# A three-block transformer kernel: the up projection of two layers from an unnormed operand, with the norm's root applied to its output banks

## The chip, the cores and the metric

The kernel runs on one core of one Trainium2 chip. The metric is the device time of one execution in microseconds, the median of three runs. TensorE is the matmul engine (PE in the rows, its weight loads PEld), VectorE is DVE, ScalarE is ACT, GpSimd is POOL, SyncE is SP and issues the DMAs.

## What is computed

The reference is a first transformer block followed by two layers of a second block. The change touches the two layers only, between the memory attention and the feed-forward part:

```python
h = rms_norm_2(x, mem_pre_g[l])
x = x + rms_norm_2(memory_cross_attention(h, mem_n, mem_w_q[l], mem_w_kv[l], mem_w_o[l]), mem_post_g[l])
h = rms_norm_2(x, ffn_pre_g[l])
x = x + rms_norm_2(conv_ffn_2(h, ffn_w_up[l], ffn_conv_w[l], ffn_conv_b[l], ffn_w_down[l]), ffn_post_g[l])
```

`rms_norm_2(x, g)` is x times one over the root of the mean of its squares (one number for each token), times the weights g (one for each feature). `conv_ffn_2` multiplies by `w_up`, runs a three-tap convolution along the tokens, gates gelu of one half with the other half, and multiplies by `w_down`. There are 512 tokens, 1024 features and 2816 gated features. All is in fp32.

## The kernel before

Activations lie with features on the partitions: `xT` is 8 tiles (KT = 8) of 128 features by 512 tokens. A product in fp32 is made of three passes over a split operand: upper half of the weights times upper half of the activations, and the two mixed products. Weights arrive in slabs of 16 blocks of 128x128 in a ring of four (`ring`); for each slab ScalarE writes the upper halves (`ring_hi`, two places, L231, the step called rounding) and VectorE the lower halves in place (`ring_lo`, L238, called halving). TensorE waits for the halving (`slab_split`) and tells by `slab_begun` that it has gone on to a slab, which releases the rounding of the next but one and the load of a later one.

`project` computes the memory output projection, 8 output tiles in 8 banks. Each tile's squares go to ScalarE (`post.square`) and are added on VectorE (`post.add_square`); TensorE sums them over the features with a matmul by ones (L767, L770), and ScalarE makes the root with Ln and Exp (`root_of_mean`, L561, L563). Then `PostNorm.vector` multiplies each tile by gain and root into `raw` (L813) and adds it to `xT`, on VectorE (L818) or, for tiles 0, 3 and 6, on GpSimd (L827). ScalarE squares the new tiles (L800), TensorE sums these (`next_sums`, L778), and ScalarE makes the second root, that of the next norm. There the stage ends; a stage is a `Block`, which every engine leaves together (L337).

`ffn` starts with `Norms` in the form `given`: VectorE multiplies `xT` by weights and root into `hT` (L687), ScalarE takes the upper half (L651), VectorE and GpSimd in turn the lower halves (L700, L709). The up projection makes 22 pairs of output tiles (a gate tile and an up tile), one slab of weights for each. Pairs 0 and 1 are made together (`two_pairs`, L1439 to L1441): k = 0 to 4 for all four banks, then the rest bank by bank. Pair n stands in banks 2(n % 4) and 2(n % 4) + 1. Pairs 2 to 5 are written out and the rest run in a loop (L1423 to L1427). For each pair ScalarE makes the center tap with the bias (`centers`, L1487), VectorE adds the two other taps from the banks (`taps`, L1534) and thereby frees the banks (`banks_free`), ScalarE applies gelu (L1492) and GpSimd gates (L1558). ScalarE and VectorE run `loop`, whose order is written out:

```python
for j in range(rest):
    if split and j != 1:
        split(eng, first_slab + max(j + 1, 2))
    body(j, j)
```

Here `split` is rounding or halving of a slab and `body` is `centers` or `taps`. So the third slab comes ahead of body 0, the fourth ahead of body 2, behind bodies 0 and 1, the fifth ahead of body 3. The down projection (`down`) starts with the gated tiles 0 and 1 while the last taps run, and goes on with tile 2, whose weights begin the second slab of the down projection; that slab is rounded behind the last gelu and the upper half of tile 2.

Of the kernel before, what the change touches and what calls it, by code (L numbers as in the profile page):

```python
# [19 lines left out]
F32 = mybir.dt.float32  # L20
F32R = mybir.dt.float32r
I32 = mybir.dt.int32
ALU = mybir.AluOpType
# [5 lines left out]
KT = D // P  # L29
# [65 lines left out]
PER_LAYER = {'params_loaded_2': 16, 'square_ready_2': 29, 'square_summed_2': 5, 'scale_ready_2': 5, 'normed_2': 40, 'upper_ready_2': 16, 'lower_ready_2': 8, 'lower_by_pool_2': 8, 'low_normed_2': 5, 'operand_rounded_2': 43, 'rotated_2': 13, 'by_sin_2': 13, 'centered_2': 1, 'sgu_square_ready_2': 1, 'var_ready_2': 1, 'rstd_ready_2': 1, 'gate_ready_2': 1, 'chunks_mixed_2': 1, 'lam_dots_2': 1, 'lam_exp_2': 1, 'tile_done_2': 72, 'out_by_act_2': 36, 'out_by_dve_2': 12, 'scored_2': 58, 'max_ready_2': 72, 'exp_done_2': 72, 'inverse_ready_2': 40, 'probs_ready_2': 72, 'turned0_2': 51, 'turned1_2': 40, 'probs_out0_2': 56, 'probs_out1_2': 34, 'summed_2': 13, 'sum_read_2': 20, 'first_out_2': 3, 'squares_added_2': 18, 'added_by_pool_2': 6, 'added_by_dve_2': 18, 'next_square_ready_2': 24, 'next_square_summed_2': 24, 'next_scale_ready_2': 3, 'memory_loaded_2': 16, 'operand_split_2': 38, 'scaled_2': 3, 'staged_2': 4, 'pair_done_2': 22, 'center_ready_2': 22, 'banks_free_2': 26, 'acted_2': 22, 'gated_2': 24, 'operand_used_2': 22}  # L95
# [26 lines left out]
def build_program(nc, stream, xT_in, ctxT_in, memT_in, pos_in, const_in, axial_in, par1_in, par2_in, out):  # L122
    stack = ExitStack()
    with stack:
# [440 lines left out]
        class Norms:  # L565
# [137 lines left out]
            halfway_scalar = halfway_vector = between_scalar = between_vector = None  # L703

# [18 lines left out]
        class PostNorm:  # L723

            def __init__(self, gain, raw, squares, scales, by_pool=True):
# [12 lines left out]
                self.next_square_ready = Signal("next_square_ready", KT)  # L740
                self.next_square_summed = Signal("next_square_summed", KT)
                self.scale_ready = Signal("scale_ready", 1)
                self.next_scale_ready = Signal("next_scale_ready", 1)
# [80 lines left out]
            def gpsimd(self, pool):  # L824
                for n in self.pool_tiles:
                    pool.wait_ge(self.normed.sem, self.normed.at(n + 1))
                    nc.gpsimd.tensor_tensor(xT[:, n, :], xT[:, n, :], self.raw[:, n, :], ALU.add)\  # L827
                        .then_inc(self.added_by_pool.sem, 1)

# [515 lines left out]
        def ffn(name, at, h, conv_w, conv_b, func, on_first, gated, work, norm, at_down, x, early, read_outs=(), post=None, sync=None):  # L1345


            EARLY = 2
# [65 lines left out]
            def tensor(pe):  # L1414
                def products(n, j):
# [3 lines left out]
                    for s in range(2):  # L1419
                        for k in range(KT):  # L1420
# [9 lines left out]
                def two_pairs():  # L1430

                    ws.first_two(pe, first_slab)
                    pe.wait_ge(banks_free.sem, banks_free.at(2))
# [11 lines left out]
                    for k in range(TOGETHER):  # L1445
# [10 lines left out]
                norm.sums(pe, range(1))  # L1456
                two_pairs()
                for j in range(2, rest):
                    products(j, j)
# [6 lines left out]
            def scalar(act):  # L1466
# [14 lines left out]
                def centers(n, j):  # L1481
                    act.wait_ge(pair_done.sem, pair_done.at(n + 1))
# [13 lines left out]
                norm.halfway_scalar = lambda act: ws.round_second(act, first_slab + 1)  # L1496
                norm.scalar(act)
# [16 lines left out]
            def vector(dve):  # L1514

                nc.vector.memset(small[:, 255:256], 0.0).then_inc(banks_free.sem, per_turn)
# [10 lines left out]
                def taps(n, j):  # L1527
                    dve.wait_ge(center_ready.sem, center_ready.at(n + 1))
                    out_ap = pair(j)
# [10 lines left out]
                norm.halfway_vector = lambda dve: ws.halve_to(dve, first_slab + 1, ws.limit)  # L1540
                norm.vector(dve)
# [40 lines left out]
        def project(name, at, x, post):  # L1582
# [4 lines left out]
            def tensor(pe):  # L1587
# [8 lines left out]
                post.next_sums(pe)  # L1596

            def scalar(act):
# [3 lines left out]
                for n in range(KT):  # L1602
                    ws.round_to(act, (at + n * KT + KT - 1) // SLAB + 1, ws.limit)
                    post.square(act, n)
                post.rms(act)
                ws.round_second(act, (at + KT * KT) // SLAB + 1)
                post.next_squares(act)
                post.next_rms(act)

            def vector(dve):  # L1610
# [10 lines left out]
                post.vector(dve, (at + KT * KT) // SLAB + 1)  # L1621

            stage(name, tensor=tensor, scalar=scalar, vector=vector, gpsimd=post.gpsimd)
# [1168 lines left out]
        def layer_body(l):  # L2792
# [244 lines left out]
            def post(gain):  # L3037
                return PostNorm(lambda n: p2(gain, 1, n), raw, squares2, scales2)
# [7 lines left out]
            with ExitStack() as here:  # L3046
# [11 lines left out]
                with ExitStack() as a:  # L3058
# [9 lines left out]
                                          for e in range(2)]) for tb in range(TB)] for t in range(2)]  # L3068
# [5 lines left out]
            project("mem_out", B2_AT["mo"], Split(h_hi, mix_lo, mix), post("mem_post"))  # L3074
# [3 lines left out]
                    lambda h: Norms([one_norm("x", lambda t: xT[:, t, :], lambda t: p2("ffn_pre", 1, t), lambda t: hT[:, t, :],  # L3078
                                              end=("split", split_hi, split_lo, None))], squares2, scales2, splits=[(h, 0)],
                                    given=True),  # L3080
# [221 lines left out]
```

## Time and profile before

| | us |
|---|---|
| median of 3 runs | 3143.72 (3142.65 to 3145.45) |
| the profiled execution's own time | 3145.32 |
| span of the profiled execution | 3143.5 |
| TensorE busy | 2919.3 (93%) |
| TensorE weight loads busy | 2286.3 (73%) |
| VectorE busy | 1541.7 (49%) |
| ScalarE busy | 1222.5 (39%) |
| GpSimd busy | 329.3 (10%) |

The span is the time from the first to the last instruction of one profiled execution. Shares of busy time are means over all stages. A row of the timeline has the start, the duration, the engine, the line, the operation, output and inputs, how many instructions are merged in it (x2), and in brackets how long the engine was idle before and what ended that. Matmuls overlap: one of 512 columns shows 0.39 us, and the next one starts about 0.23 us after it.

### The profile page before, as it was taken

To read this page: it belongs to the slowest core of one execution; us is meant where nothing else is said; L and a number is where in the kernel's file an instruction comes from. 1 tells how busy PE (TensorE), PEld (TensorE's weight loads), DVE (VectorE), ACT (ScalarE), POOL (GpSimd) and SP (SyncE) were. 2 spreads that over 40 slices of the span, in tenths; PEclk is the share of its full clock that TensorE was granted. 3 is DMA by queue.
4 is the path that set the end of the run, shared out by engine and by line. 5 is a ranking of instruction groups with operands and counts; after the bars stand their busy time and mean duration, and the time that the engine had idled before them with its cause. 6 is when DMAs were issued, how large, how long until landed. Compare 5 with 4: busy or idle time off the path is not lost. (4 is left out here: it accounts for less than half of the span.)

```text
span 3143.5 us, 38727 instructions
## 1 busy us (share of the span) xinstructions
PE 2919.3 (93%) x14576; PEld 2286.3 (73%) x14576; DVE 1541.7 (49%) x2161; ACT 1222.5 (39%) x1821; POOL 329.3 (10%) x286
## 2 busy tenths in 40 slices
PE   6989887999989999899899989999899899899998
PEld 2879765688768888586587768887676577678875
DVE  3357246555544443456753455443465663444433
ACT  3752424532233332334543343333424552333333
POOL 0010004500001100003000121100104001011100
PEclk8999998999999999999899999999899899999999
DMA  6100210044422222120032112222120131122222
GB/s 236 67 28 1 87 54 1 2 164 161 157 74 101 93 94 94 63 81 28 28 108 94 54 69 105 94 103 81 68 76 6 41 134 54 54 94 94 99 102 89
DMA packets 43552, 254.04 MB, mean 81 GB/s; under 512 B 4608, under 2 KB 6784, under 8 KB 15872
## 3 DMA queue, kind: packets, MB, share of 16 engines
q1 hardware_dynamic: 43392, 251.87, 22.5%
q8 instruction: 105, 1.72, 0.2%
q14 instruction: 55, 0.45, 0.0%
HBM read 249.75 MB, written 2.10 MB: 80 GB/s over the span
## 5 line engine op out<-in xcount | busy, mean ns | idle before, releaser
L238 DVE TENSOR_TENSOR ring_lo<-ring,ring_hi 128x2048 fp32r<-128x2048 f32 x201 | 460.8, 2292 | 815.2 <-ACT ring_hi L231 814.9
L289 PE MATMUL bank<-h_hi,ring_hi 128*128 128x512 f32 x1360 | 545.9, 401 | 18.4 <-DVE ring_lo L238 7.5
L231 ACT ACTIVATE ring_hi<-ring 128x2048 fp32r<-128x2048 f32 x201 | 383.7, 1909 | 453.9 <-PE bank L289 340.5
L289 PE MATMUL bank<-h_hi,ring_lo 128*128 128x512 f32 x1360 | 534.6, 393 | 0.0
L1423 PE MATMUL bank<-h_hi,ring_hi 128*128 128x512 f32 x960 | 374.1, 390 | 5.7 <-DVE ring_lo L238 5.7
L1427 PE MATMUL bank<-h_hi,ring_lo 128*128 128x512 f32 x960 | 373.5, 389 | 0.0
L1426 PE MATMUL bank<-h_lo,ring_hi 128*128 128x512 f32 x960 | 373.5, 389 | 0.0
L289 PEld LDWEIGHTS bank<-h_hi,ring_hi 128*128 128x128 f32 x1360 | 257.2, 189 | 82.3 <-issue 16.5
L289 PEld LDWEIGHTS bank<-h_hi,ring_lo 128*128 128x128 f32 x1360 | 256.6, 189 | 59.0
L289 PE MATMUL bank<-h_lo,ring_hi 128*128 128x512 f32 x624 | 244.2, 391 | 0.0
L1423 PEld LDWEIGHTS bank<-h_hi,ring_hi 128*128 128x128 f32 x960 | 180.2, 188 | 45.2 <-issue 5.5
L289 PE MATMUL bank<-gated_lo,ring_hi 128*128 128x512 f32 x528 | 208.0, 394 | 0.0
L1427 PEld LDWEIGHTS bank<-h_hi,ring_lo 128*128 128x128 f32 x960 | 180.2, 188 | 37.8
L1426 PEld LDWEIGHTS bank<-h_lo,ring_hi 128*128 128x128 f32 x960 | 180.2, 188 | 37.2
L1534 DVE SCALAR_TENSOR_TENSOR mix<-bank,par,mix 128x511 f32<-128x511 f32 x176 | 123.8, 745 | 131.2 <-ACT mix L1487 124.9
L289 PEld LDWEIGHTS bank<-h_lo,ring_hi 128*128 128x128 f32 x624 | 118.1, 189 | 27.7 <-issue 3.9
L1487 ACT ACTIVATE mix<-bank,par 128x512 f32<-128x512 f32 x88 | 63.7, 774 | 150.8 <-PE bank L1427 150.8
L289 PE MATMUL bank<-mix_lo,ring_hi 128*128 128x512 f32 x272 | 116.2, 427 | 4.9 <-PEq L337 4.9
L289 PEld LDWEIGHTS bank<-gated_lo,ring_hi 128*128 128x128 f32 x528 | 99.2, 188 | 22.8
L1558 POOL TENSOR_TENSOR gated<-mix 128x512 f32 (+1 forms) x44 | 57.1, 1297 | 425.2 <-ACT mix L1492 425.2
L1231 POOL TENSOR_TENSOR squares<-squares,stat 128x512 f32<-128x512 f32 x64 | 65.2, 1040 | 330.3 <-DVE stat L1193 330.3
L1534 DVE SCALAR_TENSOR_TENSOR conv<-bank,par,conv 128x511 f32<-128x511 f32 x88 | 61.9, 745 | 65.5 <-ACT conv L1487 62.4
(442 smaller groups left out, 4938.1 us busy)
## 6 DMA issues: line engine op xcount, KB each, us to landing
ring<-in_stream SPq DMA_DIRECT2D x209, 1024.0 KB, 4.8
mod_w<-in_stream SPq DMA_DIRECT2D x64, 256.0 KB, 4.7
xT<-in_xT SPq DMA_DIRECT2D x2, 2048.0 KB, 14.8
const<-in_const SPq DMA_DIRECT2D x1, 2306.5 KB, 16.0
par<-in_par SPq DMA_DIRECT2D x3, 696.0 KB, 3.9
memT<-in_memT SPq DMA_DIRECT2D x2, 1024.0 KB, 4.8
out<-xT SPq DMA_DIRECT2D x1, 2048.0 KB, 6.3
ctxT<-in_ctxT SPq DMA_DIRECT2D x1, 1024.0 KB, 4.8
```

Source lines behind the costliest of these rows:

```text
L231: nc.scalar.activation(self.slab_hi(slab + j), self.slab(slab + j), ACT.Copy).then_inc(slab_rounded, 1)
L238: nc.vector.tensor_tensor(lower, self.slab(slab + j), self.slab_hi(slab + j).bitcast(F32), ALU.subtract)\
L289: ins = nc.tensor.matmul(out, lhsT, rhs, start=start and w is w_hi and x is x_hi, stop=stop and w is w_lo)
L1231: nc.gpsimd.tensor_tensor(p, p, stat[:, u % 2, 2, g:g + 1].to_broadcast([P, p.shape[1]]), ALU.mult)\
L1423: first = nc.tensor.matmul(out_ap[s], w_hi, x_hi, start=k == 0, stop=False)
L1426: nc.tensor.matmul(out_ap[s], w_hi, x_lo, start=False, stop=False)
L1427: last = nc.tensor.matmul(out_ap[s], w_lo, x_hi, start=False, stop=k == KT - 1)
L1487: last = nc.scalar.activation(work[:, j % 2, s, :], out_ap[s], ACT.Identity, bias=conv_b(col), scale=conv_w(2 * FT + col))
L1534: last = nc.vector.scalar_tensor_tensor(w, out_ap[s][:, 1 - lo:T - lo], conv_w(col), w, ALU.mult, ALU.add)
L1558: nc.gpsimd.tensor_tensor(gated(n), work[:, j % 2, 0, :], work[:, j % 2, 1, :], ALU.mult)\
```

## The change

In the two layers the up projection no longer waits for the second root. A class `Unnormed` stands in place of `Norms`. Its operand is the new `xT` times the norm's weights, without the root: ScalarE takes the upper half with the weights as the scale of an `Identity`, VectorE the lower half as x times weights less the upper half. The steps for new tiles, which were in `project`, now run at the head of the feed-forward stage, all additions on VectorE; `project` ends with its first root. ScalarE copies banks 1 to 3 to `raw` there (`LEFT`), so that the first two pairs can use banks 0 to 3 while later tiles are still read from banks 4 to 7. TensorE starts with the first three k of pair 0 alone, then of pair 1 (`AHEAD`). The third slab is split ahead of the squares of tiles 4 to 7; the squares are added on VectorE, one matmul sums them behind the third pair, into bank 7, and the root follows. The second half of the fourth pair, which uses bank 7, waits for it. Each pair of banks is multiplied by the root in place by VectorE (two instructions at the head of `taps`) before its center is taken. The first block's feed-forward part is left as it was.

```diff
+        class Unnormed:
+            late = True
+            ...
+            def sum(self, pe):
+                pe.wait_ge(self.squares_added.sem, self.squares_added.at(KT - 1))
+                nc.tensor.matmul(bank[:, 7, :], con("ones"), self.square_place(0), start=True, stop=True).then_inc(self.summed.sem, 1)
+
+            def scalar(self, act):
+                ...
+                    nc.scalar.activation(split_hi(n), xT[:, n, :], ACT.Identity, scale=self.gain(n)).then_inc(self.upper_ready.sem, 1)
+                    if n == 1:
+                        self.halfway_scalar(act)
+                    if n < SQUARES:
+                        nc.scalar.activation(self.square_place(n), xT[:, n, :], ACT.Square).then_inc(self.squared.sem, 1)
+                self.third_scalar(act)
+                for n in range(SQUARES, KT):
+                    act.wait_ge(self.squares_added.sem, self.squares_added.at(n - SQUARES + 1))
+                    nc.scalar.activation(self.square_place(n), xT[:, n, :], ACT.Square).then_inc(self.squared.sem, 1)
+                act.wait_ge(self.summed.sem, self.summed.at(1))
+                root_of_mean(act, self.scale, bank[:, 7, :]).then_inc(self.scale_ready.sem, 1)
+            ...
+            def vector(self, dve):
+                post, LAG = self.post, 1
+                dve.wait_ge(post.scale_ready.sem, post.scale_ready.at(1))
+                dve.wait_ge(post.left.sem, post.left.at(len(post.LEFT)))
+                for n in range(KT + LAG):
+                    if n < KT:
+                        src = post.raw[:, n, :] if n == 0 or n in post.LEFT else bank[:, n, :]
+                        nc.vector.scalar_tensor_tensor(post.raw[:, n, :], src, post.gain(n), post.scale, ALU.mult, ALU.mult)\
+                            .then_inc(post.normed.sem, 1)
+                        if n not in post.pool_tiles:
+                            dve.wait_ge(post.normed.sem, post.normed.at(n + 1))
+                            nc.vector.tensor_tensor(xT[:, n, :], xT[:, n, :], post.raw[:, n, :], ALU.add)\
+                                .then_inc(post.added_by_dve.sem, 1)
+                    if n >= LAG:
+                        k = n - LAG
+                        dve.wait_ge(self.upper_ready.sem, self.upper_ready.at(k + 1))
+                        nc.vector.scalar_tensor_tensor(split_lo(k), xT[:, k, :], self.gain(k), split_hi(k).bitcast(F32),
+                                                       ALU.mult, ALU.subtract).then_inc(self.lower_ready.sem, 1)
+                    if n == 3:
+                        self.halfway_vector(dve)
+                self.third_vector(dve)
+                nc.vector.memset(small[:, 255:256], 0.0).then_inc(self.banks_free.sem, self.per_turn)
+                for n in range(1, KT):
+                    self.add_square(dve, n)
+                dve.wait_ge(self.scale_ready.sem, self.scale_ready.at(1))
...
                 for j in range(rest):
-                    if split and j != 1:
+                    if split and j != 1 and not (norm.late and j == 0):
                         split(eng, first_slab + max(j + 1, 2))
                     body(j, j)
...
                     for s in range(2):
+                        if norm.late and isinstance(n, int) and n == 3 and s == 1:
+                            pe.wait_ge(norm.scale_ready.sem, norm.scale_ready.at(1))
...
+                        norm.banks_left(pe)
+                        pe.wait_ge(slab_split, ws.count(first_slab) - WHOLE_SLABS)
+                        for k in range(AHEAD):
+                            for n in range(2):
+                                first = part_of(n, k)
+                                if k == 0 and n == 0:
+                                    first.then_inc(slab_begun, 1)
+                        pe.wait_ge(slab_split, ws.count(first_slab + 1) - WHOLE_SLABS)
+                        for k in range(AHEAD):
+                            for n in range(2, 4):
+                                part_of(n, k)
...
                 for j in range(2, rest):
+                    if norm.late and j == 3:
+                        norm.sum(pe)
                     products(j, j)
...
                 def centers(n, j):
-                    act.wait_ge(pair_done.sem, pair_done.at(n + 1))
+                    done = norm.scaled if norm.late else pair_done
+                    act.wait_ge(done.sem, done.at(n + 1))
...
                 def taps(n, j):
+                    out_ap = pair(j)
+                    if norm.late:
+                        dve.wait_ge(pair_done.sem, pair_done.at(n + 1))
+                        for s in range(2):
+                            last = nc.vector.tensor_tensor(out_ap[s], out_ap[s], norm.scale, ALU.mult)
+                        last.then_inc(norm.scaled.sem, 1)
                     dve.wait_ge(center_ready.sem, center_ready.at(n + 1))
...
                     post.square(act, n)
+                    if n in post.LEFT:
+                        nc.scalar.activation(post.raw[:, n, :], bank[:, n, :], ACT.Copy).then_inc(post.left.sem, 1)
                 post.rms(act)
-                ws.round_second(act, (at + KT * KT) // SLAB + 1)
-                post.next_squares(act)
-                post.next_rms(act)
```

## Rows read from the trace of the kernel before

**Rows 1.** Busy time by stretch, both layers: length, then each engine's busy time, clock.

```profile
1805.62:1862.02 56.40, 45.71 (x165) 32.10 (x164) 31.96 (x37) 25.17 (x33) 13.48 (x10) 0.94 0.16 57
2730.70:2787.07 56.37, 45.69 (x165) 32.11 (x164) 31.97 (x37) 25.15 (x33) 13.48 (x10) 0.94 0.16 57
```

**Rows 2.** Timeline of all engines, first layer, from the projection's end to the first up matmul.

```profile
1805.90 0.60 ACT L754 ACTIVATE squares<-bank 128x512 f32<-128x512 f32 x1 [4.95 <-PE bank L289]
1806.55 1.12 PE L770 MATMUL bank<-squares,const 128*128 128x512 f32 x2
1809.14 0.75 DVE L813 SCALAR_TENSOR_TENSOR raw<-raw,par,scales 128x512 f32<-128x512 f32 x1 [7.46 <-ACT scales L563]
...
1821.57 0.63 ACT L563 ACTIVATE scales<-scales 128x512 f32<-128x512 f32 x1
1822.54 0.06 DVE L1516 MEMSET small<- 128x1 f32 x1 [2.40 <-PEq L337]
...
1825.27 0.52 PE L1439 MATMUL bank<-h_hi,ring_hi 128*128 128x512 f32 x1 [4.50 <-DVE h_lo L700]
```

**Rows 3.** Timeline of VectorE in the mix stage: new tiles of x, first layer.

```profile
1617.49 0.75 DVE L1848 SCALAR_TENSOR_TENSOR raw<-bank,par,scales 128x512 f32<-128x512 f32 x1
1618.27 0.69 DVE L1851 TENSOR_TENSOR xT<-xT,raw 128x512 f32<-128x512 f32 x1
1618.88 0.75 DVE L1848 SCALAR_TENSOR_TENSOR raw<-bank,par,scales 128x512 f32<-128x512 f32 x1
```

**Rows 4.** Timelines of ScalarE, TensorE and VectorE, first layer, second to fourth pair.

```profile
1845.12 1.92 ACT L231 ACTIVATE ring_hi<-ring 128x2048 fp32r<-128x2048 f32 x1 [11.64 <-PE bank L1439]
1848.39 1.28 ACT L1492 ACT_TABLE_LOAD   x1
1849.49 0.49 PE L1423 MATMUL bank<-h_hi,ring_hi 128*128 128x512 f32 x1 [0.56 <-DVE ring_lo L238]
1852.74 1.43 ACT L1487 ACTIVATE mix<-bank,par 128x512 f32<-128x512 f32 x2
1854.21 2.89 DVE L1534 SCALAR_TENSOR_TENSOR mix<-bank,par,mix 128x511 f32<-128x511 f32 x4 [2.04 <-ACT mix L1487]
1859.60 2.29 DVE L238 TENSOR_TENSOR ring_lo<-ring,ring_hi 128x2048 fp32r<-128x2048 f32 x1 [2.50 <-ACT ring_hi L231]
1862.02 0.49 PE L1423 MATMUL bank<-h_hi,ring_hi 128*128 128x512 f32 x1 [1.36 <-DVE ring_lo L238]
```

**Rows 5.** Timelines of ScalarE and VectorE, first layer: sixth pair, then two pairs of the loop.

```profile
1895.08 1.45 ACT L1487 ACTIVATE mix<-bank,par 128x512 f32<-128x512 f32 x2 [4.04 <-PE bank L1427]
1903.01 2.29 DVE L238 TENSOR_TENSOR ring_lo<-ring,ring_hi 128x2048 fp32r<-128x2048 f32 x1 [0.36 <-ACT ring_hi L231]
...
2014.91 1.45 ACT L1487 ACTIVATE mix<-bank,par 128x512 f32<-128x512 f32 x2 [3.83 <-PE bank L1427]
2021.99 2.29 DVE L238 TENSOR_TENSOR ring_lo<-ring,ring_hi 128x2048 fp32r<-128x2048 f32 x1 [2.50 <-ACT ring_hi L231]
2025.79 1.45 ACT L1487 ACTIVATE mix<-bank,par 128x512 f32<-128x512 f32 x2 [3.83 <-PE bank L1427]
```

**Rows 6.** Timeline of VectorE and TensorE, first layer, start of the down projection.

```profile
2080.54 1.29 DVE L1521 TENSOR_TENSOR gated_lo<-gated,h_hi 128x512 fp32r<-128x512 f32 x2
2080.68 0.50 PE L289 MATMUL bank<-h_hi,ring_hi 128*128 128x512 f32 x1 [0.44 <-DVE ring_lo L238]
```

**Rows 7.** Groups by line and shape, VectorE, whole span: count, busy us, mean ns.

```profile
L2900 DVE TENSOR_TENSOR mix<-bank,tables 128x512 f32<-128x512 f32 x26 | 17.9, 688 | 10.6 <-PE bank L2895 10.6
L1184 DVE TENSOR_TENSOR bank<-bank,const 128x128 f32<-128x128 f32 x48 | 12.6, 293 | 19.3 <-PE bank L1099 19.3
```

**Rows 8.** Busy time by stretch around the longest idle time in the layers, columns as above.

```profile
2211.93:2219.91 7.98, 0.00 (x0) 0.00 (x1) 2.73 (x5) 3.20 (x5) 0.58 (x1) 0.68 0.03 8
2219.91:2225.00 5.09, 5.09 (x12) 4.03 (x13) 5.09 (x5) 1.75 (x4) 2.73 (x2) 0.50 0.55 204
```

More of the change, by code:

```diff
@@ L703, in build_program @@
             halfway_scalar = halfway_vector = between_scalar = between_vector = None
+            late = False
             def gpsimd(self, pool):
@@ L723, in build_program, with __init__ @@
         class PostNorm:
-            def __init__(self, gain, raw, squares, scales, by_pool=True):
+            LEFT = (1, 2, 3)
+            def __init__(self, gain, raw, squares, scales, by_pool=True, followed=True):
                 if not by_pool:
@@ L1430, in two_pairs @@
                 def two_pairs():
-                    ws.first_two(pe, first_slab)
-                    pe.wait_ge(banks_free.sem, banks_free.at(2))
+                    if not norm.late:
+                        ws.first_two(pe, first_slab)
+                        pe.wait_ge(banks_free.sem, banks_free.at(2))
                     def part_of(n, k):
@@ L1444, in part_of @@
                         return first
-                    for k in range(TOGETHER):
+                    if norm.late:
+                        assert first_slab == ws.begun and not ws.pending
+                        norm.banks_left(pe)
[9 more added lines that the diff above has]
+                                part_of(n, k)
+                        ws.begun += 2
+                    for k in range(AHEAD if norm.late else 0, TOGETHER):
                         for n in range(4):
@@ L1454, in two_pairs @@
                                 first.then_inc(slab_begun, 1)
-                norm.sums(pe, range(1))
+                if not norm.late:
+                    norm.sums(pe, range(1))
                 two_pairs()
                 for j in range(2, rest):
+                    if norm.late and j == 3:
+                        norm.sum(pe)
                     products(j, j)
@@ L1514, in vector @@
             def vector(dve):
-                nc.vector.memset(small[:, 255:256], 0.0).then_inc(banks_free.sem, per_turn)
+                if not norm.late:
+                    nc.vector.memset(small[:, 255:256], 0.0).then_inc(banks_free.sem, per_turn)
                 def lower(k):
@@ L1595, in tensor @@
                 post.sum(pe, KT - 1)
-                post.next_sums(pe)
+            post.left = Signal("left", len(post.LEFT), shares="turned0")
             def scalar(act):
@@ L1620, in vector @@
                     post.add_square(dve, n)
[L1621 to L1623 removed]
+            stage(name, tensor=tensor, scalar=scalar, vector=vector)
         def mix_and_memory(x, post, memT, mem_hi, mem_lo, k_out, v_out, h_gain, sub_gain, sync):
@@ L3037, in post @@
             def post(gain):
-                return PostNorm(lambda n: p2(gain, 1, n), raw, squares2, scales2)
+                return PostNorm(lambda n: p2(gain, 1, n), raw, squares2, scales2, by_pool=False, followed=False)
             class Memory:
@@ L3073, in layer_body @@
                               shared_out=True)
-            project("mem_out", B2_AT["mo"], Split(h_hi, mix_lo, mix), post("mem_post"))
+            mem_post = post("mem_post")
+            project("mem_out", B2_AT["mo"], Split(h_hi, mix_lo, mix), mem_post)
             up_down("2", B2_AT, ACT.Gelu_apprx_tanh, True, col(par2, PAR2["conv_w"]), col(par2, PAR2["conv_b"]),
-                    lambda h: Norms([one_norm("x", lambda t: xT[:, t, :], lambda t: p2("ffn_pre", 1, t), lambda t: hT[:, t, :],
-                                              end=("split", split_hi, split_lo, None))], squares2, scales2, splits=[(h, 0)],
-                                    given=True),
+                    lambda h: Unnormed(mem_post, lambda t: p2("ffn_pre", 1, t), h),
                     post=lambda: PostNorm(lambda n: post_gain[:, n:n + 1], raw, squares2, scales2), sync=load_params, work=mix[:, 0:4, :].rearrange("p (u s) n -> p u s n", u=2), early_of="mix")
```

46 lines of the change are left out of this document (40 added, 6 removed).

## Prediction

> **What bounds the kernel now.** I read the busy shares first, then the clock and busy time of the stretch that is rewritten, then the timeline of each engine in it. TensorE bounds the kernel as a whole, so a change is worth what it adds to or takes from TensorE's gaps. In each layer the stretch from the end of the memory output projection to the start of the fourth pair of the up projection holds 45.7 us of TensorE work in 56.4 us, and the two layers agree to 0.03 us [rows 1]. I work one layer out and double it.
>
> The gaps of that stretch: the first root's sum starts at 1806.55 and VectorE starts with its result at 1809.14, 2.59 later. Then come eight new x tiles, their squares, a second sum and a second root (exponential done at 1822.20), the join of the stages (VectorE goes on at 1822.54, 0.34 later), and the first up matmul at 1825.27 [rows 2]. Pairs 0 and 1 (the first two) share one block of matmuls; the third pair starts at 1849.49 and the fourth at 1862.02, the latter after an idle 1.36 us that the fourth slab's split ends [rows 4]. From there pairs follow each other every 10.88 us, 0.227 us a matmul for 48 [rows 5].
>
> **Part 1, the front: a gain.** The second sum and root leave the way to the first matmul. The new stage starts behind its join, about 1809.14 + 0.3 = 1809.45. VectorE then does for each tile a gain-and-root step, an addition that waits for it, and one tile later the lower half of the split. The same pair of instructions, with the same wait, stands in the mix stage: 0.78 from start to start, then 0.61, so 1.39 a tile [rows 3]; the lower half is one more scalar_tensor_tensor, 0.66 to the next start and 0.75 to its own end, by the same rows and the overlap seen there. The first lower half ends 2 x 1.39 + 0.75 = 3.53 after the start, so the first matmul comes at about 1813.0, 12.2 earlier than now. TensorE then waits for VectorE: the second slab's halves follow four tiles (4 x 1.39) and three lower halves (3 x 0.66) and 2.29 of splitting, +9.8 us, with its hop 9.96. Behind that are 18 matmuls of banks 2 and 3, 24 for two more k and 18 that finish pair 0: 60 x 0.227 = 13.6, up to +23.6, and the last lower half (+18.8) is in time. There the third slab's rounding is released; today it starts at 1845.12 and the third pair 4.37 later [rows 4], with a hop 4.5. Third pair: 1809.45 + 23.6 + 4.5 = 1837.5 against 1849.49, a **gain of 11.9**. Additions moved from GpSimd to VectorE are in the 1.39; GpSimd keeps only the gating, and SyncE's loads hang on the same counts of begun slabs, so neither queue is moved past. The three copies to `raw` lie in ScalarE's 4.95 us of waiting between squares [rows 2]; without that cover they would cost 1.8 (three of 0.60).
>
> **Part 2, the fourth pair: a loss that is larger.** The sum now stands on TensorE behind the third pair, which takes some 11.1 us (1862.02 - 1.36 - 1849.49, less a hop [rows 4]; rounding, halving, seven additions of squares at 0.69 and four squares all lie under it; uncovered, some 5 us). Sum at 1848.6, root in VectorE's hands 2.59 later: 1851.2. Only then may VectorE scale pair 0, ScalarE take its center and VectorE its taps, and the same again for pair 1. In the order of `loop` the fourth slab is rounded and halved behind these two bodies (j == 2), and TensorE's fourth pair waits for it. So what queues behind the new wait on the root is two bodies and a split. Priced by rows: two scalings take 1.29, as two plain 512-wide subtractions do [rows 6]. No row shows a 512-wide product in place in a bank: one that reads a bank takes 0.688, one that reads and writes a bank 128 wide 0.293 [rows 7]; a tap on a bank pair costs 0.72 of 2.89/4 [rows 4]. The bounds are 1.29 to 1.45 for two, and I take 1.29, by the plain product out of a bank. Center start to taps' end is 1854.21 + 2.89 - 1852.74 = 4.36; center 1 to the fourth pair's first matmul is 1862.02 - 1852.74 = 9.28, gelu, rounding, halving and hop included [rows 4]. Chain: 1.29 + 0.04 + 4.36 + 1.25 + 0.04 + 9.28 = 16.3. The gelu table (1.28) loads beside the taps, as now [rows 4]; uncovered it would add that much. Fourth pair at 1851.2 + 16.3 = 1867.5, against 1862.02: **later by 5.4**. The gap before it grows from 1.36 to about 18.8, of which the sum's matmul fills 1.1.
>
> **Part 3, the clock.** Behind its 7.98 us of idling, the granted clock was 0.50 for 5.09 us of busy matmuls and 1.00 afterwards [rows 8]: 2.5 us lost. The front's gap is that of today or shorter and its slow stretch falls where TensorE waits for VectorE anyway. The new gap before the fourth pair is over twice that one, so the fourth pair should start at 1.2 GHz. Bounds 0 (as behind today's 1.36) and 5.0 (twice the row), taken at **2.2**, just under the row; its own split chain (10.5) is shorter than the pair, so all of it shows.
>
> **Part 4, the steady pairs.** Today the way from a center's start (2014.91) to the end of the next halves but one (2021.99 + 2.29) is 9.37, the period 10.88 [rows 5]. The scaling is put ahead of the center: 9.37 + 1.29 + 0.04 = 10.70, with 0.13 to TensorE (1859.60 + 2.29 to 1862.02 [rows 4]) 10.83. The next matmul is due about 0.25 after the next center's start, 11.13, its weights 0.2 earlier. It fits with 0.1 to 0.3 to spare: **cost 0**, bounds 0 and 0.3 a pair. Once a layer it doesn't fit: at the sixth pair the early halves of the gated product stand in between, and the way is 1903.01 + 2.29 - 1895.08 = 10.22 [rows 5], so 11.68 against 11.13: **0.5**.
>
> **Part 5, the down projection.** Its second slab's halves already come late: TensorE idles 0.44 for them at 2080.68 [rows 6], and they hang on the last pair's center, taps and gelu. The last scaling moves them by **1.3**. Banks 2 and 3, freed by the last taps, are asked for 36 matmuls (8.2 us) after the pair, against 6 us.
>
> **Sum.** Per layer 5.4 + 2.2 + 0.5 + 1.3 = 9.4, both layers 18.8. The profiled execution took 3145.32 (span 3143.5), 1.6 above the median of 3143.72: 3164.1 on the one, **3162.5** on the other, 0.6% slower.
>
> **The rivals.**
> (A) The steady loop turns into the bound. If two scalings need 1.5 or more with their waits, each of some 17 pairs a layer waits about 0.2: 17 x 2 x 0.2 = 7, so 3169; at 0.3 it is 3173. For it: the margin is a tenth or two. Against: two like instructions of 0.69 take 1.29 together [rows 6], they overlap. [...] Chance 0.17.
> (B) Faster. The point that decides is how long the fourth slab waits behind the root: break-even is a fourth pair no later than 1862.02 - 2.2 - 0.5 - 1.3 = 1858.0, 6.8 us after the root. That would be so if ScalarE's rounding and VectorE's halving of the fourth slab went ahead of the two bodies, as their data are there early. Then the fourth pair follows the sum at 1849.7, and if the fifth slab is let through as well, each layer gains 12.3 - 0.5 - 1.3 = 10.5: 3123. Against: no such move is in the text of the loop, and today the same rounding follows pair 1's gelu, with the halves at 1859.60, 10 us after the third slab was begun [rows 4]. Chance 0.05.
> (C) Within 0.2%. The loss in part 2 is a difference of long chains (11.9 won, 17.4 lost); if the fourth pair waits 2 us less than I add up and starts at full clock, a layer loses 9.4 - 2 - 2.2 - 2.1 (scaling wholly overlapped, no late halves) = 3.1, together 6.2: 3150. For it: nothing but the size of the terms. Chance 0.10.
> That the change doesn't do what it says is not separate: the front's matmuls need the unscaled operand.
>
> **How the numbers follow.** The forecast as worked out, slower by 9 to 27 us, has 0.68. With A (0.17) slower has 0.85, C gives same 0.10, B faster 0.05. A difference of 0.2%, 6.3 us, is about what a measurement of this kernel can tell from none. The range leaves out B and the far half of C, and takes in the clock's bounds (-4.4 to +5.6 for two layers), the scalings' and A at up to 0.3 a pair: 3153 to 3173.
>
> **What would show it.** Right: the first up matmul of a layer about 12 us earlier, a TensorE gap of 17 to 19 us before the fourth pair that ends on `ring_lo`, half clock just behind it, pairs still 10.88 apart, and a gap of near 1.8 us in the down projection. Wrong: no such gap (B), or pairs 11.0 or more apart (A). If bank products take far over 0.7, both part 2 and part 4 grow together.

## The result, and the profile after

The changed kernel takes **3169.58 us** (median of 4 runs, 3166.55 to 3172.41) against 3143.18 for the kernel before on the same chips (4 runs, 3139.29 to 3145.45): the ratio is 1.0081, 95% interval 1.0069 to 1.0093, so 22 to 29 us slower. The forecast was 3162.5, with a range of 3153 to 3173. The profiled execution of the changed kernel took 3171.41, its span is 3169.6.

The page of the changed kernel, span and busy times:

```profile
span 3169.6 us, 38813 instructions
PE 2911.0 (92%) x14548; PEld 2279.8 (72%) x14548; DVE 1599.4 (50%) x2261; ACT 1225.8 (39%) x1827; POOL 307.5 (10%) x272
```

TensorE does 8.3 us less and the kernel takes 26 us more: what was added is waiting. The timeline of TensorE, first layer, shows where: these are the rows with an idle time in brackets from the first up matmul to the down projection, three like the last but one left out (at 1979.21, 2001.57 and 2023.93, idle 0.26 to 0.29).

```profile
1809.55 0.79 PE L1529 MATMUL bank<-h_hi,ring_hi 128*128 128x512 f32 x1 [5.50 <-DVE h_lo L904]
1834.65 0.49 PE L1512 MATMUL bank<-h_hi,ring_hi 128*128 128x512 f32 x1 [0.56 <-DVE small L909]
1865.26 0.79 PE L1512 MATMUL bank<-h_hi,ring_hi 128*128 128x512 f32 x1 [18.58 <-DVE ring_lo L238]
1912.16 0.49 PE L1512 MATMUL bank<-h_hi,ring_hi 128*128 128x512 f32 x1 [0.91 <-DVE ring_lo L238]
1934.52 0.49 PE L1512 MATMUL bank<-h_hi,ring_hi 128*128 128x512 f32 x1 [0.27 <-DVE ring_lo L238]
1956.88 0.49 PE L1512 MATMUL bank<-h_hi,ring_hi 128*128 128x512 f32 x1 [0.29 <-DVE ring_lo L238]
...
2046.30 0.49 PE L1512 MATMUL bank<-h_hi,ring_hi 128*128 128x512 f32 x1 [0.31 <-DVE ring_lo L238]
2068.65 0.49 PE L1512 MATMUL bank<-h_hi,ring_hi 128*128 128x512 f32 x1 [0.26 <-DVE ring_lo L238]
2092.83 0.50 PE L289 MATMUL bank<-h_hi,ring_hi 128*128 128x512 f32 x1 [1.80 <-DVE ring_lo L238]
```

These answer to the TensorE rows of [rows 2, 4, 6]. Every wait behind the third pair ends on `ring_lo`, the halving of a weight slab. The waits at 1912.16 to 2068.65 come every second pair and have no counterpart before. In this execution the whole layer starts earlier, though nothing ahead of it was changed: the first root's Exp ends at 1805.48 instead of 1809.11, that is 3.63 sooner. So I compare distances, and add 3.63 where a row is set against one of before.

The distance from the first up matmul to the end of the wait at the down projection was 2080.68 - 1825.27 = 255.41 [rows 2, 6]; it is now 2092.83 - 1809.55 = 283.28, 27.9 longer, of which the earlier start of the matmuls pays 12.1. The net loss is 15.8 a layer. The second layer shows the same gaps (5.50, 18.58, 0.93, 1.81) and a distance of 283.41. Twice 15.8 is 31.6. Of this, 3.6 is the earlier start of the first layer, and 2.2 comes back in the first layer in stages that the change does not touch: from the wait at the down projection to the end of the longest idle time it is 2229.90 - 2092.83 = 137.07 instead of 2219.91 - 2080.68 = 139.23 [rows 6, 8]. With that, 31.6 - 3.6 - 2.2 = 25.8, against 26.1 between the two spans. Of the 3.63 by which this execution is ahead, 1.7 arises at one place in the first block, at a sum of squares that the change leaves as it was: its 16 matmuls take 8.83 at a granted clock of 0.81 in the execution of before (from 888.96), and 7.13 at 1.00 in this one (from 887.96). Why the clock differs there, and where the other differences in untouched stages come from, stays open; over this run and those below that share the head of the stage, the first up matmul of the first layer lies between 1809.55 and 1813.24.

The chain that the fourth pair waits for, in the timelines of VectorE and ScalarE of the changed kernel (the answer to [rows 4]):

```profile
1847.48 0.63 ACT L563 ACTIVATE scales<-scales 128x512 f32<-128x512 f32 x1
1848.23 1.30 DVE L1643 TENSOR_TENSOR bank<-bank,scales 128x512 f32<-128x512 f32 x2 [7.68 <-ACT scales L563]
1849.93 1.45 ACT L1596 ACTIVATE mix<-bank,par 128x512 f32<-128x512 f32 x2 [1.82 <-DVE bank L1643]
1851.41 1.41 DVE L1650 SCALAR_TENSOR_TENSOR mix<-bank,par,mix 128x511 f32<-128x511 f32 x2 [1.87 <-ACT mix L1596]
1853.25 1.41 DVE L1650 SCALAR_TENSOR_TENSOR mix<-bank,par,mix 128x511 f32<-128x511 f32 x2 [0.44 <-issue]
1854.58 1.28 DVE L1643 TENSOR_TENSOR bank<-bank,scales 128x512 f32<-128x512 f32 x2
1855.98 1.45 ACT L1596 ACTIVATE mix<-bank,par 128x512 f32<-128x512 f32 x2 [0.66 <-DVE bank L1643]
...
1860.91 1.89 ACT L231 ACTIVATE ring_hi<-ring 128x2048 fp32r<-128x2048 f32 x1
1862.84 2.29 DVE L238 TENSOR_TENSOR ring_lo<-ring,ring_hi 128x2048 fp32r<-128x2048 f32 x1 [2.50 <-ACT ring_hi L231]
```

From the root in VectorE's hands (1848.23) to the fourth pair's first matmul (1865.26) is 17.03: two bodies, then rounding and halving of the fourth slab, as Part 2 put it.

The steady loop, timelines of TensorE, VectorE and ScalarE of the changed kernel (the answer to [rows 5]):

```profile
2012.37 0.40 PE L1516 MATMUL bank<-h_hi,ring_lo 128*128 128x512 f32 x1
2012.80 1.30 DVE L1643 TENSOR_TENSOR bank<-bank,scales 128x512 f32<-128x512 f32 x2 [0.52 <-PE bank L1516]
2014.39 1.45 ACT L1596 ACTIVATE mix<-bank,par 128x512 f32<-128x512 f32 x2 [4.43 <-DVE bank L1643]
...
2021.47 2.29 DVE L238 TENSOR_TENSOR ring_lo<-ring,ring_hi 128x2048 fp32r<-128x2048 f32 x1 [2.50 <-ACT ring_hi L231]
2023.28 0.39 PE L1516 MATMUL bank<-h_hi,ring_lo 128*128 128x512 f32 x1
2023.93 0.49 PE L1512 MATMUL bank<-h_hi,ring_hi 128*128 128x512 f32 x1 [0.26 <-DVE ring_lo L238]
```

A pair ends at 2012.37, is scaled from 2012.80, and its halves' chain reaches TensorE at 2023.93, 11.13 later. The pair in between is over at 2023.28, so its successor would have followed at 2023.51. And the clock, busy time by stretch behind the long gap (columns as in [rows 1]):

```profile
1865.20:1869.00 3.80, 3.74 (x9) 2.98 (x10) 2.21 (x4) 1.45 (x2) 0.00 (x0) 0.50 0.45 125
1869.00:1872.00 3.00, 3.00 (x14) 2.46 (x13) 1.75 (x3) 1.15 (x2) 0.44 (x1) 0.92 0.46 191
1872.00:1876.00 4.00, 4.00 (x20) 3.30 (x19) 2.29 (x1) 1.29 (x1) 0.85 (x1) 1.00 0.00 0
```

### The profile page after: what moved, and what is told of

Same layout as the page of the kernel before. It is cut to its first block and busy times, and to the rows that moved or that the text cites. A ratio compares the mean times of both kernels' runs of the same rounds, so it can differ in the third digit from the quotient of the medians.

```text
span 3169.6 us, 38813 instructions
## 1 busy us (share of the span) xinstructions
PE 2911.0 (92%) x14548; PEld 2279.8 (72%) x14548; DVE 1599.4 (50%) x2261; ACT 1225.8 (39%) x1827; POOL 307.5 (10%) x272
```

## The experiments

The theory that the comparison left: two orders of work carry the loss. At the handover the fourth slab's split is queued behind the root and two bodies; in the loop, and at the down projection, the next slab's split is queued behind a body that the scaling has lengthened. The rival is a price: the scaling's own time or the clock, whatever the order.

**The fourth slab's split ahead of the root's wait** (`fourth_ahead`). ScalarE rounds it behind the last squares, VectorE halves it behind the last addition of squares; the fifth and later splits keep their places.

```diff
+                self.fourth_scalar(act)
                 act.wait_ge(self.summed.sem, self.summed.at(1))
...
+                self.fourth_vector(dve)
                 dve.wait_ge(self.scale_ready.sem, self.scale_ready.at(1))
...
+                norm.fourth_scalar = lambda act: ws.round(act, first_slab + 3)
...
+                norm.fourth_vector = lambda dve: ws.halve(dve, first_slab + 3)
```

> The changed kernel (3169.6), with the fourth slab rounded and halved ahead of the root (behind the squares, during the third pair); the fifth and later slabs stay behind the bodies as they were. Theory (order): TensorE waits for a split that queues behind the bodies, so the 18.6 us gap before the fourth pair shrinks to the sum's matmul, about 1 us, and a new gap of some 14 us opens before the fifth pair, whose slab is behind three bodies; net about 4 us a layer, 3161. Rival (root): TensorE waits for the root itself, which bank 7 needs; then the gap stays near 18 us, before or inside the fourth pair, and the time near 3169.

Measured 3165.18, ratio 1.0061 (1.0044 to 1.0077). Timeline of TensorE, first layer:

```profile
1837.99 0.49 PE L1527 MATMUL bank<-h_hi,ring_hi 128*128 128x512 f32 x1 [0.56 <-DVE small L910]
1873.67 0.79 PE L1527 MATMUL bank<-h_hi,ring_hi 128*128 128x512 f32 x1 [12.71 <-DVE ring_lo L238]
```

The gap before the fourth pair is gone, so the order made it. Most of it has moved to the fifth pair, whose split still follows bodies 0, 1 and 2. The distance from first up matmul to the down projection's wait is 2091.06 - 1812.75 = 278.31, 5.0 less than with the change; the waits in the loop (0.25 to 0.31) and at the down projection (1.81) are where they were.

**Without the scaling** (`no_scaling`): all 88 multiplications and their signal left out, so that the result lacks the norm's root.

```diff
-                    if norm.late:
-                        dve.wait_ge(pair_done.sem, pair_done.at(n + 1))
-                        for s in range(2):
-                            last = nc.vector.tensor_tensor(out_ap[s], out_ap[s], norm.scale, ALU.mult)
-                        last.then_inc(norm.scaled.sem, 1)
```

> The changed kernel without the 88 multiplications of banks by the root (44 a layer), so the up projection of the two layers lacks the norm's root; centers wait for the pair itself, all else is left, the wait for the root too. Theory (chain): the pair-after-next waits in the loop (0.3 us shown, 0.6 us of time each, 7 a layer) vanish, the gap before the fourth pair shrinks by two scalings with their hops, 3.2 us, to about 15.4, and the down projection's gap falls from 1.8 to about 0.4: some 9.5 us a layer, 3150 to 3152. Rival (something else in the loop, as loads or bank traffic): waits every second pair stay, only the 3.2 and 1.4 go, 3160.

Measured 3151.69, ratio 1.0023 (1.0013 to 1.0032), 17.9 less than the changed kernel. Timeline of TensorE, first layer:

```profile
1862.73 0.79 PE L1511 MATMUL bank<-h_hi,ring_hi 128*128 128x512 f32 x1 [15.53 <-DVE ring_lo L238]
2083.21 0.50 PE L289 MATMUL bank<-h_hi,ring_hi 128*128 128x512 f32 x1 [0.44 <-DVE ring_lo L238]
```

Between these two rows TensorE waits nowhere for over 0.2, and the down projection's wait is that of before, 0.44 [rows 6]. So the waits of the loop and 1.36 at the down projection come from the scaling. The long gap is only 3.05 shorter: it belongs to the order behind the root, not to the scaling's price. The distance is 2083.21 - 1810.05 = 273.16, 10.1 below the change's.

**Splits one slab further ahead, in the loop and at its entry** (`loop_ahead`, then `loop_ahead_2`). In the loop body n splits slab n + 2 instead of n + 1: ScalarE rounds it ahead of the center, VectorE halves it between the scaling and the taps. The handover up to the fourth pair stays. `PLAN` names the slabs (counted from 0) that a body written out splits. In those `loop_ahead` halves behind the scaling too:

```diff
+            PLAN, LAST, FORI, PRE = {2: (3,), 3: (4,), 4: (5,), 5: (6,)}, (7,), 2, False
...
+                    for j in range(rest):
+                        body(j, j, [lambda s=s: split(eng, first_slab + s) for s in PLAN.get(j, ())])
...
+                            body(it * per_turn + (rest + j), rest + j,
+                                 [lambda: split(eng, first_slab + rest, it, j + FORI)])
...
                         last.then_inc(norm.scaled.sem, 1)
+                    for one in splits:
+                        one()
                     dve.wait_ge(center_ready.sem, center_ready.at(n + 1))
```

> The changed kernel with the slabs of the written-out pairs split as they were up to the sixth pair, one slab more split behind the sixth body, and then in the loop the split of the slab after next ahead of each body (VectorE scales first, halves next, taps last). Theory (chain): the split no longer hangs on the body of the same pair, so the waits of every second pair go (4.2 us a layer), the down projection's 1.8 us goes too, and the gap before the fourth pair stays at 18.6: about 6 to 7 us a layer, 3156. Rival (bank traffic: VectorE's in-place products slow TensorE or ScalarE): the two-pair period stays 22.4 against 21.8 before the change, and the time stays above 3165.

Measured 3189.62, ratio 1.0141 (1.0124 to 1.0158): a miss. Timeline of TensorE, first layer, the first of three such gaps (the others 3.66 and 3.69, at 1900.60 and 1917.89):

```profile
1884.15 0.49 PE L1525 MATMUL bank<-h_hi,ring_hi 128*128 128x512 f32 x1 [3.65 <-DVE ring_lo L238]
```

In the pairs written out a body still splits the very next slab. Behind the scaling its halving waits for the pair's end (VectorE: scaling at 1880.54, halving at 1881.75), so TensorE stands still for scaling and halving together, 3.5. In the loop, one slab further ahead, the same order has no wait. `loop_ahead_2` halves ahead of the scaling in the pairs written out:

```diff
+                    if isinstance(n, int):
+                        for one in splits:
+                            one()
                     if norm.late:
```

> As loop_ahead, but in the written-out pairs the slab is halved ahead of the scalings, as in the changed kernel; only in the loop does VectorE scale first and halve next, always the slab after next. loop_ahead itself had put the scalings, which wait for the pair, ahead of the halving that the next pair needs, and opened three gaps of 3.65 us a layer. Theory (chain): the gap before the fourth pair stays at 18.6, the three new gaps go, no waits in the loop or at the down projection: 3169.6 less 2 x (1.2 + 4.2 + 1.8), 3155. Rival (moving the split in the loop costs by itself, as bodies pile up): no better than 3165.

Measured 3159.34, ratio 1.0053 (1.0037 to 1.0068). Timelines of TensorE and ScalarE, and VectorE, first layer:

```profile
1867.57 0.79 PE L1525 MATMUL bank<-h_hi,ring_hi 128*128 128x512 f32 x1 [18.59 <-DVE ring_lo L238]
...
2011.89 1.92 ACT L231 ACTIVATE ring_hi<-ring 128x2048 fp32r<-128x2048 f32 x1 [3.08 <-PE bank L1525]
2013.83 2.29 DVE L238 TENSOR_TENSOR ring_lo<-ring,ring_hi 128x2048 fp32r<-128x2048 f32 x1 [0.88 <-ACT ring_hi L231]
2022.54 1.30 DVE L1661 TENSOR_TENSOR bank<-bank,scales 128x512 f32<-128x512 f32 x2 [3.52 <-PE bank L1529]
```

The 18.59 stays, and it is the last wait of over 0.2 up to and including the down projection's start. All 88 scalings are there, at the same 1.30 for two, and cost TensorE nothing: halving now ends at 2016.1, and VectorE still idles 3.52 before the next scaling. The loss in the loop was one of order, too.

**Both orders together** (`all_ahead`): `fourth_ahead` plus the loop of `loop_ahead`, with the fifth slab's split in body 0, the sixth's in body 2, and so on.

```diff
+            PLAN, LAST, FORI, PRE = {0: (4,), 2: (5,), 3: (6,), 5: (7,)}, (), 2, True
```

> Both together: the fourth slab ahead of the root, the fifth beside the first body, and from the third body on always the slab after next ahead of the body. Theory (order and chain): no gap of over 2 us is left between the first up matmul and the down projection, so the 11.2 us won at the front stay: per layer 17.5 + 2 (clock) + 1.2 + 4.2 + 1.8 less than the changed kernel, 3116, and 27 less than the kernel before. Rival (backlog): the bodies that queue up behind the root cost TensorE somewhere else, as free banks for the fifth or sixth pair, 5 to 7 us a layer: about 3128.

Measured **3115.63** (3115.23 to 3119.26), ratio 0.991 (0.9894 to 0.9927): 28 us faster than before the change. Timelines of TensorE, ScalarE and VectorE, first layer; the first row is the last wait of over 0.2 up to the down projection's stage:

```profile
1837.08 0.49 PE L1527 MATMUL bank<-h_hi,ring_hi 128*128 128x512 f32 x1 [0.56 <-DVE small L910]
...
1850.46 1.90 ACT L231 ACTIVATE ring_hi<-ring 128x2048 fp32r<-128x2048 f32 x1
1850.68 1.30 DVE L1661 TENSOR_TENSOR bank<-bank,scales 128x512 f32<-128x512 f32 x2 [5.46 <-ACT scales L563]
1852.27 1.43 ACT L1613 ACTIVATE mix<-bank,par 128x512 f32<-128x512 f32 x2
1852.39 2.29 DVE L238 TENSOR_TENSOR ring_lo<-ring,ring_hi 128x2048 fp32r<-128x2048 f32 x1 [0.41 <-ACT ring_hi L231]
```

Right behind the root ScalarE rounds the fifth slab beside VectorE's scaling, and the halving lies beside the center. The front's gain at the third pair, 11.2 a layer, is kept, and the 1.36 and 0.44 that the kernel before waits at the fourth pair and the down projection [rows 4, 6] fall away: 2 x (11.2 + 1.8) = 26.

**The same order without the change** (`before_ahead`): the kernel before, with the splits of all three feed-forward stages one slab further ahead.

```diff
-                    if split and j != 1:
-                        split(eng, first_slab + max(j + 1, 2))
+                    if split:
+                        split(eng, first_slab + j + 2)
...
-                            split(eng, first_slab + rest, it, j + 1)
+                            split(eng, first_slab + rest, it, j + 2)
```

> The kernel before the change, with the split of the slab after next ahead of each body in all three feed-forward stages, written-out pairs and loop; the root stays ahead of the up projection. It prices the order alone. Theory (the order matters because the root's chain puts bodies in TensorE's way): here only the gaps of 1.36 and 0.44 us go in each layer, with the like in the first block 3 to 6 us in all: 3138 to 3141 against 3144. Rival (the order, not the moved root, makes all_ahead fast): near 3120.

Measured 3133.53, ratio 0.9967 (0.9955 to 0.9979), 10 us faster than the kernel before, below the 3138 to 3141 that was expected and well above its rival's 3120. The gain is more than the waits it removes explain: in its trace those at the fourth pair and the down projection are gone in all three stages, 1.8 each, 5.4 in all. The two profiled executions are 13.8 apart in span, and 3.4 of this lies at two sums of squares in the first block that the edit doesn't touch: 16 matmuls take 8.83 at each of them in the trace of before and 7.13 here. Whether the order has a part in that, and where the rest comes from, is open. On top of the change the order is worth 54 (3169.58 to 3115.63), so most of `all_ahead`'s gain needs both. With the same order in the first block's stage as well (`all_ahead_3`):

> all_ahead with the same order in the first block's feed-forward stage too. Theory: the first block's gaps of the same kind, 1 to 2 us, go as well: 3113 to 3115 against 3144 before. Rival: the first block's stage has no such gap in TensorE's way, 3116 as all_ahead.

Measured 3112.98 (3111.2 to 3118.45), ratio 0.99 (0.9884 to 0.9915), not to be told from `all_ahead`. Against `before_ahead`, which has the same order in all three stages, the change itself is worth 20 us here.

**The clock** (`filled_gap`, then `filled_gap_2`): 72, then 82 matmuls into the idle bank 6 behind the root's sum, so that TensorE is busy through the long gap.

```diff
                         norm.sum(pe)
+                        for _ in range(FILL):
+                            nc.tensor.matmul(bank[:, 6, :], ws.parts((first_slab + 2) * SLAB)[0], h.part(pe, 0)[0], start=True, stop=True)
```

> The changed kernel with 72 matmuls of 512 columns more in each layer, on TensorE behind the root's sum, into bank 6, which the fourth pair starts afresh; their results are thrown away. They fill 16.3 of the 18.6 us in which TensorE idles. Theory (clock): the fourth pair keeps full clock and takes 11.1 us instead of 13, the gap's end does not move, so about 2 us a layer are won although work is added: 3165. Rival (the clock's part is not real: the fourth pair is slow for another reason, as its second half waiting for the root): it takes 13 us still, and the time is 3169 to 3170.

Measured 3174.68, ratio 1.0098 (1.0083 to 1.0114). The 72 ended too early, and this run decides nothing on the price. Busy time by stretch, first layer (columns as in [rows 1]); the fourth pair starts at 1869.03 behind an idle 2.24:

```profile
1866.00:1869.00 3.00, 0.80 (x4) 0.33 (x2) 2.39 (x2) 0.57 (x1) 0.14 (x1) 1.00 0.00 0
1869.00:1872.00 3.00, 2.97 (x9) 2.35 (x10) 1.41 (x3) 1.45 (x2) 0.00 (x0) 0.65 0.37 115
1872.00:1876.00 4.00, 4.00 (x16) 3.20 (x15) 2.51 (x4) 1.38 (x2) 0.67 (x1) 0.83 0.42 176
```

The clock fell behind 2.24 us of idling as well. From the fourth pair to the wait at the loop's entry it is 46.57, against 46.90 with the change: next to nothing won.

> As filled_gap, with 82 extra matmuls a layer in place of 72. In filled_gap the last 2.24 us of the gap stayed idle and the clock still stood at 0.50 for some 3.5 us at the head of the fourth pair, which took nearly as long as without the filling; so it did not answer its question. 82 matmuls end within 0.3 us of the gap's end. Theory (clock): no stretch at 0.50, the fourth pair takes 11 us, and the layer's stretch from the first up matmul to the down projection is 2 us shorter than the changed kernel's 283.3, or less where the later waits take it back: time 3167 to 3172. Rival (the fourth pair is slow for another reason): it still takes 13 us, at full clock.

Measured 3172.07 (3169.07 to 3175.53), ratio 1.0092 (1.0075 to 1.0108). The same view, with no idle time before the fourth pair:

```profile
1863.00:1866.00 3.00, 3.00 (x15) 2.17 (x13) 2.46 (x2) 0.50 (x1) 0.06 (x1) 1.00 0.00 0
1866.00:1870.00 4.00, 4.00 (x18) 3.29 (x19) 2.40 (x4) 1.45 (x2) 0.00 (x0) 1.00 0.55 186
```

The clock stays at 1.00, and from the third pair to the wait at the loop's entry it is 1910.90 - 1835.32 = 75.58 instead of 1912.16 - 1834.65 = 77.51. The gap's end has not moved: the fourth pair starts at 1865.96, 30.64 after the third, against 30.61 with the change. So the half clock costs 1.9 a layer. The whole time, 3172.07 against 3169.58, does not show it; the untouched stages vary by microseconds between executions, one sum of squares of the first block alone by 1.7, as above.

## Why the prediction was right, and where it was wrong

Direction held, and so did the place and the mechanism of the larger loss: slower, by a gap before the fourth pair that ends on the halving of its slab. The loss in the loop, put at nothing, came as well: 18.8 was forecast and 26.4 measured. That 3169.58 still lies in the range is owed to its upper end, which took in rival A at 0.3 a pair, and not to the sum as it was worked out. Per layer, by the prediction's parts:

| | forecast | measured | from |
|---|---|---|---|
| first up matmul earlier | 12.2 | 12.1 | 1809.55 + 3.63 against 1825.27 |
| third pair earlier (Part 1) | 11.9 | 11.2 | 1834.65 + 3.63 against 1849.49 |
| fourth pair later (Part 2) | 5.4 | 6.9 | 1865.26 + 3.63 against 1862.02 |
| half clock (Part 3) | 2.2 | 1.9 | `filled_gap_2` |
| entry of the loop (Part 4) | 0.5 | 1.2 | idle 0.91 at 1912.16, and 0.3 on top as for the loop's waits (idle 0.29, cost 0.60) |
| loop (Part 4) | 0 | 4.2 | 2068.65 - 1912.16 = 156.49 against 14 pairs of 10.88 |
| down projection (Part 5) | 1.3 | 1.4 | idle 1.80 against 0.44 |
| loss a layer | 9.4 | 15.6 | sum of the last five; by the distance 15.8 |

**Part 1** held but for 0.7: the rounding of the third slab was released 20.7 after the first up matmul, not 20.05. TensorE did not wait for VectorE on the way, as Part 1 had it. The front's gap was 5.50, longer than the 4.50 of before [rows 2] and not "that of today or shorter", as Part 3 had it; behind it the granted clock was 0.51 from 1809.55 to 1815.00, and so the first 18 matmuls took until 1816.25, 6.70, where the second slab's halves had been expected after 6.43. The rounding then starts 0.43 behind the start of the matmul that releases it (1829.85 to 1830.28), where a hop of 0.13 had been reckoned. The additions on VectorE and ScalarE's copies stayed hidden, as argued.

**Part 2** held in its order, and nearly in its gap: its 18.8 took in the sum's matmul, and counted so the gap is 19.60, from the sum's start at 1845.66 (18.58 without it). The chain is 17.03 instead of 16.3: the second center to the fourth pair is 9.28 to the hundredth, so what precedes it is 0.77 longer. The step from a scaled bank to ScalarE, taken at 0.04, is 0.40 for the first pair (1848.23 + 1.30 to 1849.93) and 0.12 for the second, and between the first pair's taps stands a pause of 0.44 that the profile puts down to issue.

**Part 3** held: 1.9 for 2.2.

**Part 4 failed, and it is the step that makes the forecast too small.** It said "It fits with 0.1 to 0.3 to spare: cost 0", from a way of 10.83 against a matmul due at 11.13. The scaling itself was priced rightly: the groups by line and shape of the changed kernel, VectorE, show

```profile
L1643 DVE TENSOR_TENSOR bank<-bank,scales 128x512 f32<-128x512 f32 x88 | 57.0, 693 | 30.5 <-ACT scales L563 15.4 <-PE bank L1516 15.1
```

693 ns each and 1.28 to 1.30 for two. Both other numbers were off. The way is 11.13, because the step from the scaled bank to ScalarE takes 0.29 in the loop (2012.80 + 1.30 to 2014.39), not 0.04, and the last step to TensorE 0.17. The due time was placed 0.25 behind the next center's start. The trace of before had the row that says otherwise; TensorE's timeline, two pairs of the loop of the kernel before:

```profile
2025.14 0.39 PE L1427 MATMUL bank<-h_hi,ring_lo 128*128 128x512 f32 x1
2025.37 0.39 PE L1423 MATMUL bank<-h_hi,ring_hi 128*128 128x512 f32 x1
```

The center of the pair that ends at 2025.14 starts at 2025.79 [rows 5]; the next pair's first matmul is 0.42 ahead of it, not 0.25 behind. With that alone put right the matmul is due at 10.88 - 0.42 = 10.46, and the way of 10.83 is late already. VectorE picks a finished pair up sooner than ScalarE did (0.43 after its last matmul's start instead of 0.65), so counted from the scaling's start the matmul is due at 2023.51 - 2012.80 = 10.71. A way of 11.13 against 10.71 is 0.42 late, and the first matmuls behind a wait follow each other more slowly (0.33, then up to 0.24), so that two pairs behind one take 0.18 more (2023.51 - 2001.57 = 21.94 against 21.76), which makes 0.60. That it strikes every second pair follows from the same numbers: a pair that starts 0.6 late gives the next slab's chain 0.6 more, so the next pair is in time, and the one behind it is late again. Two pairs take 22.36 instead of 21.76, seven times: 4.2 a layer, 0.3 a pair on the mean. `no_scaling` and `loop_ahead_2` both take these waits away, the one without the scaling, the other with it.

**Part 5** held: 1.36 for 1.3, gone in `no_scaling` and in `loop_ahead_2`.

**Rival A** had the outcome: pairs 11.18 apart on the mean, over the 11.0 that was named as its sign, and its time of 3169. Its condition, 1.5 or more for two scalings "with their waits", was met by the step to ScalarE (1.30 + 0.29), not by slow products. The Trainium skill ("VectorE: DVE Perf Modes", section "The DRAIN you can't avoid") says that the next VectorE instruction does not start until the pipe is empty, but that one that is not held back starts earlier. Two of 693 ns in full would take 1.39; the rows show 1.28 to 1.30, which agrees with the second, and the waits do not come from there. By the rows of before, read as above, a chance of 0.17 for A was too low. **Rival B**'s mechanism is right as well: with both splits let through, and the loop's order changed too, `all_ahead` took 3115.63, against its 3123; the change leaves both where they are. **Rival C** did not come.

## What to carry to other kernels

When a wait is put at the head of an engine's queue, look first at what else stands behind it in that queue: the split of a weight slab had its data early, and its place behind the wait cost more than the new arithmetic. Moving the splits ahead took 54 us from the changed kernel, leaving the scalings out 18; with the splits moved the same change is 28 us faster than the kernel before, of which the order gives 10 by itself. When a loop has a margin of tenths, take the due time from the consumer's own rows (the next matmul's start), not from another engine's start beside it, and count a step between engines wherever a new instruction is put between two engines. The wait that came only every second turn here was the sign of a chain longer than the period by less than one late turn gives back, and a slab more of lead removed it.

## What the runs showed of the hardware

- A product in place in a bank (128x512, fp32) takes 693 ns, like one that only reads a bank [rows 7], and two take 1.28 to 1.30. ScalarE starts on the scaled bank 0.29 later in the loop, where 0.04 had been reckoned.
- VectorE starts on a finished pair 0.43 after the start of its last matmul, ScalarE in the kernel before 0.65 (2025.14 to 2025.79).
- TensorE came out of an idle 18.58 at a granted clock of 0.50, that is 1.2 GHz, and lost 1.9 us. Behind an idle 2.24 (`filled_gap`) the pair began at full clock and then fell, to a mean of 0.65 in the first 3 us (one execution); behind the idle 1.36 of the kernel before [rows 4] the pair ran at 1.00 (1862.00 to 1870.00). The same 16 matmuls of a sum in the first block ran at 0.81 in one execution and at 1.00 in another, 8.83 against 7.13 us.
